# Head loop of an mLSTM mixer: side projections spread evenly, late output gates applied at the end, broadcast rows fetched through DRAM

**Profiler page.** How to read it: one execution, slowest core, us unless ns; L and a number is a source line. 1 busy time by engine, 2 the same in 40 slices (tenths; PEclk the granted TensorE clock), 3 DMA queues, 4 the chain that set the end, 5 groups by cost and what they waited for, 6 DMA issues and landing times.

```text
span 2691.0 us, 38118 instructions
## 1 busy us (share of the span) xinstructions
PE 2336.5 (87%) x16872; PEld 1520.1 (56%) x16872; DVE 744.4 (28%) x1501; ACT 369.2 (14%) x837; POOL 26.1 (1%) x48
## 2 busy tenths in 40 slices
PE   8999999989999999899989997888799876656564
PEld 6788688477886884445545555554454543323322
DVE  1201472022014730534443221222211441101111
ACT  1211000012210000225433000000102320000000
POOL 0000000000000000000000000000000000000000
PEclk9999999999999999999989999999999988878777
DMA  8443786453436873300044999999910078999996
GB/s 296 153 145 126 242 290 219 146 199 130 152 125 230 286 249 128 135 0 1 1 188 160 423 426 426 426 426 427 381 68 0 0 302 365 427 427 427 428 427 283
DMA packets 165415, 651.84 MB, mean 242 GB/s; under 512 B 7846, under 2 KB 55298, under 8 KB 140290
## 3 DMA queue, kind: packets, MB, share of 16 engines
q1 hardware_dynamic: 161680, 639.66, 61.1%
q0 software_dynamic: 3056, 8.79, 1.0%
q10 hardware_dynamic: 514, 0.94, 0.1%
HBM read 648.27 MB, written 1.08 MB: 241 GB/s over the span
## 4 chain that ended last, share of the span: by engine, by line
PE 55%; issue 28%; DMA 12%; DVE 3%; ACT 1%; DVEq 0%; POOL 0%; SPq 0%; ACTq 0%; POOLq 0%
PE psum L2012 11%; DMA ring<-in_moe_w_up 9%; PE psum L1856 8%; PE psum L1933 6%; PE psum L2028 5%; PE psum L464 4%; PE psum L661 4%; PE psum L1921 3%; PE psum L588 2%; PE psum L456 2%; DMA ring<-in_moe_w_gate 2%; PE psum L678 1%; PE psum L1834 1%; PE psum L1882 1%; DMA ring<-in_moe_w_down 1%
## 5 line engine op out<-in xcount | busy, mean ns | idle before, releaser
L661 PE MATMUL psum<-ring,arena 128*32 128x256 f32 x5952 | 390.9, 419 | 168.7 <-DMA ring<-in_moe_w_up 83.6
L661 PEld LDWEIGHTS psum<-ring,arena 128*32 128x32 f32 x5952 | 212.4, 119 | 343.1 <-issue 143.7
L2012 PE MATMUL psum<-ht,ring 128*128 128x256 f32 x1408 | 311.1, 382 | 2.1 <-ACT ht L2068 2.1
L2012 PEld LDWEIGHTS psum<-ht,ring 128*128 128x128 f32 x1408 | 267.4, 191 | 44.4 <-issue 9.1
L678 PE MATMUL psum<-ring,lnp 128*32 128x256 f32 x3072 | 194.5, 408 | 69.2 <-DMA ring<-in_moe_w_down 63.8
L464 PE MATMUL psum<-ring,ht 128*128 128x512 f32 x448 | 195.0, 594 | 0.0
L678 PEld LDWEIGHTS psum<-ring,lnp 128*32 128x32 f32 x3072 | 104.5, 116 | 158.5 <-DMA ring<-in_moe_w_down 50.6
L1419 DVE TENSOR_TENSOR arena<-psum,gb_moe 32x512 f32<-32x512 f32 (+1 forms) x128 | 70.9, 554 | 373.6 <-PE psum L678 372.3
L1933 PE MATMUL psum<-ht,ring 128*128 128x256 f32 x768 | 166.7, 380 | 0.0
L1933 PEld LDWEIGHTS psum<-ht,ring 128*128 128x128 f32 x768 | 146.3, 190 | 20.3 <-issue 1.0
L2028 PE MATMUL psum<-ring,arena 128*128 128x512 f32 x352 | 151.6, 593 | 1.9 <-DVE arena L2309 1.9
(11 more groups left out here) (350 smaller groups left out, 1933.5 us busy)
## 6 DMA issues: line engine op xcount, KB each, us to landing
ring<-in_moe_w_gate SPq DMA_DIRECT2D x64, 2048.0 KB
ring<-in_moe_w_down SPq DMA_DIRECT2D x64, 2048.0 KB
ring<-in_moe_w_up SPq DMA_DIRECT2D x60, 2048.0 KB
ring<-in_w_in SPq DMA_DIRECT2D x52, 1024.0 KB
ring<-in_ada_w SPq DMA_DIRECT2D x48, 1024.0 KB
ring<-in_w_ffn_gate SPq DMA_DIRECT2D x22, 1024.0 KB
ring<-in_w_ffn_up SPq DMA_DIRECT2D x22, 1024.0 KB
ring<-in_w_ffn_down SPq DMA_DIRECT2D x20, 1024.0 KB
```

The lines of the kernel that those rows point to most:

```text
L661: last = mm(bank[32 * j:32 * j + 32, SPLIT * m:SPLIT * m + SPLIT], x_four[:, k, e % 4, SLOTS * m:SLOTS * m + SLOTS], row[:, SPLIT * j:SPLI ...
L2012: last = mm(bank[:, SEQ * u:SEQ * u + SEQ], slot[:, k, SEQ * u + P * h:SEQ * u + P * h + P], xT[:, k, :], start=k == 0, stop=k == KT - 1)
```

**Starting point.**

| what | value |
|---|---|
| time, median of 3 runs | 2691.89 us (2689.46 to 2693.79) |
| profiled execution, its own time | 2692.8 us |
| its span | 2691.0 us |
| TensorE matmul busy | 2336.5 us (87%), 16872 instructions |
| VectorE busy | 744.4 us (28%) |
| ScalarE busy | 369.2 us (14%) |
| mean granted TensorE clock | 0.948 |
| DMA | 651.84 MB, mean 242 GB/s |

**Reference program.**

```python
def second_block(x, c, ctx, c_ctx, ...):
    for i in range(2):
        mod_l = jnp.split(c_lat @ ada_w[i] + ada_b[i], 6, axis=-1)
        mod_c = jnp.split(c_con @ ada_w[i] + ada_b[i], 6, axis=-1)
        h_lat = modulate(rmsnorm(x, norm_mix_g[i]), mod_l[0], mod_l[1])
        h_ctx = modulate(rmsnorm(ctx, norm_mix_g[i]), mod_c[0], mod_c[1])
        o_ctx, o_lat = mlstm_mixer(...) if i == 0 else retention_mixer(...)
        x = x + mod_l[2] * o_lat                       # gate rows, one per stream
        x = x + mod_l[5] * expert_choice_ffn(modulate(rmsnorm(x, ...)), ...)
        ...                                            # the same for ctx in layer 0
    return rmsnorm(x, final_norm_g)

# mLSTM, 8 heads, two directions, per head and direction (chunked in the reference):
#   dmat[i, j] = cumf[i] - cumf[j] + ig[j]   (j before i),  m[i] = running maximum
#   w[i, j]    = (q[i] . k[j]) * exp(dmat[i, j] - m[i])
#   h[i]       = (w @ v)[i] / max(|sum_j w[i, j]|, exp(-m[i]))
def finish(y, o):                                      # y: heads of both directions, summed
    y = y * lax.rsqrt(jnp.mean(y * y, axis=-1, keepdims=True) + EPS)
    y = y.reshape(b_, t_, h_ * d_) * norm_g * jax.nn.sigmoid(o)
    return y @ w_out
```

**Patch.**

1. The side tiles are dealt out as two beside head 0, one beside each of heads 1 to 7, and the last one behind the loop.
2. The running-maximum rows are stored to DRAM once and read back broadcast to 128 partitions, one head at a time into two alternating buffers, by DMAs of GpSimd; the `mb` products and ScalarE's copies of them go.
3. The output gates of heads 4 to 7 go to a buffer of their own (`o_late`) and are multiplied in at the end; the heads themselves are written straight to `og`.
4. The gate rows `gb` are read broadcast from DRAM in both mixers; the bias is added to them in the two layers of the first block (four small VectorE additions per layer), and the `gbc` products, ScalarE's copies and VectorE's diagonals of the mixers go.
5. The weights lie in the ring slots of the third and fourth panel, so `w_out` goes to the slots of the first two.
6. Of the output projection's first tile, the first four of eight blocks are done before the last four blocks are transposed.

```diff
-BESIDE0 = {0: [("o", 0, 2), ("o", 0, 3)], 1: [("v", 1, 0)], 2: [("v", 1, 1)], 3: [("v", 1, 2), ("v", 1, 3)],
-           4: [("o", 1, 0), ("o", 1, 1)], 5: [("o", 1, 2), ("o", 1, 3)]}
+BESIDE0 = {0: [("o", 0, 2), ("o", 0, 3)], 1: [("v", 1, 0)], 2: [("v", 1, 1)], 3: [("v", 1, 2)], 4: [("v", 1, 3)],
+           5: [("o", 1, 0)], 6: [("o", 1, 1)], 7: [("o", 1, 2)]}
+BEHIND0 = [("o", 1, 3)]
...
-    for m in range(2):
+    for m in (2, 3):
         banks.release[banks.stage_panels["mix0"][0] + m] = (banks.full("mix0", ("h", HEADS - 1, 3)), 0, 0)
...
-    wbuf = [[ring[:, m, 0:1280], ring[:, m, 1280:2560]] for m in range(2)]
+    wbuf = [[ring[:, m, 0:1280], ring[:, m, 1280:2560]] for m in (2, 3)]
+    o_late = view(gb_moe[:, :, :].rearrange("p a b -> p (a b)"), 4, HALF)
-    m_neg = view(lnp[:, 1, :], 2, HALF)
+    m_neg = [view(lnp[:, 1, :], 2, HALF), view(arena[:, 14880:15904], 2, HALF)]
+    head_rows = nc.dram_tensor("head_rows", (64, HALF), F32, kind="Internal").ap()
... gpsimd
+        pool.wait_ge(Q["rows_ready"], 1)
+        pool.dma_start(head_rows, lf_rows[0:64, :]).then_inc(rows_saved, 16)
+        pool.wait_ge(rows_saved, 16)
+        by_head = head_rows.rearrange("(o d r) t -> o d r t", o=1, d=2)
+        for h in range(HEADS):
+            if h == 1:
+                pool.wait_ge(pe_done, banks.full("mix0", ("aT",)))
+            elif h:
+                pool.wait_ge(Q["exp_w_ready"], h - 1)
+            pool.dma_start(m_neg[h % 2], by_head[:, :, h, :].to_broadcast([P, 2, HALF])).then_inc(rows_in[h % 2], 16)
+        pool.wait_ge(pe_done, banks.full("mix0", ("o", 1, 3)))
+        for s in (CTX, LAT):
+            pool.dma_start(gb[:, s, :], mods_rows[0, 1 - s:2 - s, 0:D].to_broadcast([P, D])).then_inc(gb_in, 16)
... tensor
-                for d in range(2):
-                    bank = open_bank(pe, "mix0", ("mb", h, d))
-                    r = 32 * d + h
-                    mm(bank, ident[0:64, r:r + 1].to_broadcast([64, P]), lf_rows[0:64, :], start=True,
-                       stop=True).then_inc(pe_done, 1)
...
-            if h == HEADS - 1:
-                gate_rows_bcast("mix0", (CTX, LAT), 0)
...
+        beside("mix0", BEHIND0)
+        def turn_heads(ks):
+            pe.wait_ge(Q["og_ready"], 1 + ks[0] // 4)
+            for k in ks:
+                transposes("mix0", ("yT", k), [og[:, t, P * k:P * k + P] for t in range(4)])
+            for k in ks:
+                wait_emptied(pe, "mix0", ("yT", k))
... project_out
+            if layer == 0:
+                turn_heads(range(4))
             slots = [panel(0, HALF), panel(0, HALF)]
+            if layer == 0:
+                for n in range(2):
+                    bank = open_bank(pe, stage, ("wo", n, first))
+                    for k in range(4):
+                        mm(bank, lhs[:, k, 0:P], slots[n][:, k, :], start=k == 0, stop=False)
+                    begun.append(bank)
+                turn_heads(range(4, KT))
... scalar
+        def gate_out(n, t):
+            dst = o_late[:, t, :] if n else og[:, t, 0:HALF]
+            take("mix0", ("o", n, t), dst, ACT.Sigmoid)
...
-                if h:
-                    act.wait_ge(Q["mdiag_ready"], 2 * h)
-                    act.wait_ge(Q["exp_w_ready"], h)
-                for d in range(2):
-                    take("mix0", ("mb", h, d), m_neg[:, d, :])
+                act.wait_ge(rows_in[h % 2], 16 * (h // 2 + 1))
...
+        for kind, n, t in BEHIND0:
+            gate_out(n, t)
-        for k in range(0, KT, 2):
+        for k in (0, 1, 2, 3, 4, 6):
             take("mix0", ("yT", k), qk[:, k, :])
... vector
+        def late_gain(t):
+            wait_emptied(dve, "mix0", ("o", 1, t))
+            step(TTo(o_late[:, t, :], o_late[:, t, :], lnp[:, 0, HALF:D], ALU.mult))
...
-                o = og[:, :, DV * (h - 1):DV * h]
-                step(TTo(o, o, y, ALU.mult))
-            if h == 6:
-                dve.wait_ge(pe_done, banks.full("mix0", ("o", 1, 3)))
-                diagonals("mix0", 0, 2, (CTX, LAT))
+                if h <= 4:
+                    o = og[:, :, DV * (h - 1):DV * h]
+                    step(TTo(o, o, yt[:, (h - 1) % 2], ALU.mult))
+            if h >= 6:
+                late_gain(h - 6)
...
         scale_heads(6, 8, 2)
+        late_gain(3)
+        for t in range(4):
+            ins = TTo(og[:, t, HALF:D], og[:, t, HALF:D], o_late[:, t, :], ALU.mult)
+        step(ins)
+        V.memset(spot(4), 0.0).then_inc(Q["og_ready"], 1)
-        for k in range(1, KT, 2):
+        for k in (5, 7):
...
```

More of the change, by code:

```diff
@@ L191, in plan_second @@
         if h < HEADS:
-            mix0 += [("mb", h, 0), ("mb", h, 1), ("s", h, 0), ("s", h, 1), ("s", h, 2)]
+            mix0 += [("s", h, 0), ("s", h, 1), ("s", h, 2)]
         for key in BESIDE0.get(h, ()):
             mix0 += [key] + [R] * (key[2] == 3)
-        if h == HEADS - 1:
-            mix0 += [("gbc", s, n) for s in (CTX, LAT) for n in range(2)]
         if h:
             mix0 += [("h", h - 1, i) for i in range(4)]
-    mix0 += [("yT", k) for k in range(KT)]
+    mix0 += BEHIND0 + [R] + [("yT", k) for k in range(KT)]
     mix0 += out_steps(range(4))
     banks.plan("mix0", mix0)
-    for m in range(2):
+    for m in (2, 3):
         banks.release[banks.stage_panels["mix0"][0] + m] = (banks.full("mix0", ("h", HEADS - 1, 3)), 0, 0)
@@ L216, in plan_second @@
             mix1 += [key] + [R] * (key[2] == 3)
-        if h == HEADS - 1:
-            mix1 += [("gbc", LAT, n) for n in range(2)]
         if h:
@@ L286, in second_block @@
     ss, rs = st[:, 0:4], st[:, 4:8]
-    mods_ffn, bias_ffn, gain_ffn = S["mods_ffn"], S["bias_ffn"], S["gain_ffn"]
+    mods_ffn, gain_ffn = S["mods_ffn"], S["gain_ffn"]
     hT = view(ht[:, :], KT, 2 * SEQ)
@@ L290, in second_block @@
     lflat = lnp[:, :, :].rearrange("p a b -> p (a b)")
+    gb_moe = sb("gb_moe", [P, STREAMS, D])
     qk = view(arena[:, 0:4096], KT, 2 * SEQ)
@@ L302, in second_block @@
     yt = view(arena[:, 13856:14880], 2, 4, DV)
-    wbuf = [[ring[:, m, 0:1280], ring[:, m, 1280:2560]] for m in range(2)]
+    wbuf = [[ring[:, m, 0:1280], ring[:, m, 1280:2560]] for m in (2, 3)]
+    o_late = view(gb_moe[:, :, :].rearrange("p a b -> p (a b)"), 4, HALF)
     wg32, wg = view(arena[:, 15936:16192], KT, 32), view(lnp[:, 1, :], KT, P)
-    m_neg = view(lnp[:, 1, :], 2, HALF)
-    aT = view(ring[:, 0, 2560:2816], 4, 64)
+    m_neg = [view(lnp[:, 1, :], 2, HALF), view(arena[:, 14880:15904], 2, HALF)]
+    head_rows = nc.dram_tensor("head_rows", (64, HALF), F32, kind="Internal").ap()
+    aT = view(ring[:, 2, 2560:2816], 4, 64)
     em = view(arena[:, 16160:16320], 4, 40)
@@ L310, in second_block @@
     gb = view(ht[:, 0:2048], STREAMS, D)
-    gate_diag = view(ht[:, 2048:4096], 4, 4, P)
     res_tmp = view(ht[:, 3072:4096], 2, HALF)
@@ L315, in second_block @@
     x_four = view(arena[:, 0:2048], KT, 4, 64)
-    gb_moe = sb("gb_moe", [P, STREAMS, D])
     y_four = view(arena[:, 2048:4096], STREAMS, D)
@@ L360, in second_block @@
     Q = {n: sem(n) for n in names}
+    gb_in = sem("gb_in")
+    mods_rows = S["mods_rows"]
+    rows_saved, rows_in = sem("rows_saved"), [sem(f"rows_in_{b}") for b in range(2)]
     side_in = [sem(f"side_in_{h}") for h in range(2)]
@@ L433, in gpsimd @@
         pool.dma_start(arena[:, 14848:15360], K["rope"]).then_inc(Q["ret_loaded"], 16)
+        pool.wait_ge(pe_done, banks.full("mix1", ("g", 1, 3)))
+        pool.dma_start(gb[:, LAT, :], mods_rows[1, 0:1, 0:D].to_broadcast([P, D])).then_inc(gb_in, 16)
         pool.wait_ge(Q["gain_free"], 2)
@@ L558, in project_out @@
             base = 4 * layer
+            begun = []
+            if layer == 0:
+                turn_heads(range(4))
             slots = [panel(0, HALF), panel(0, HALF)]
+            if layer == 0:
[5 more added lines that the diff above has]
+                turn_heads(range(4, KT))
             def raw_T(t, m):
@@ L580, in project_out @@
                         route(logits, tiles[:-1], range(KT))
-                    bank = open_bank(pe, stage, ("wo", n, t))
-                    for k in range(KT):
+                    bank = begun[n] if begun and t == first else open_bank(pe, stage, ("wo", n, t))
+                    for k in range(4 if begun and t == first else 0, KT):
                         if k == 4 and n == 0 and t != first:
@@ L608, in moe @@
             transposes(stage, ("afT",), [aff2[:, t, :] for t in range(TT)])
-            gate_rows_bcast(stage, src, 4 if layer == 0 else 10)
+            gate_rows_bcast(stage, src, 4 * layer)
             bank = open_bank(pe, stage, ("idx0",))
@@ L753, in tensor @@
             beside("mix1", BESIDE1.get(h, ()))
-            if h == HEADS - 1:
-                gate_rows_bcast("mix1", (LAT,), 8)
             if h:
@@ L777, in gate_diag_of, with head_out @@
     def gate_diag_of(stage):
-        return gate_diag if stage.startswith("mix") else view(lflat[:, 0:2048], 4, 4, P)
+        return view(lflat[:, 0:2048], 4, 4, P)
```

(80 more changed lines are left out.)

7 lines of the change are left out of this document (removed).

**Effect.** Change in run time: -1.5%.

The changed kernel took 2653.49 us (median of 4 runs, 2651.05 to 2655.42) where the kernel before took 2692.84 us beside it: ratio 0.9849, 95% interval [0.9832, 0.9866], or 39.4 us less. A second set of runs gave 2657.91 us (2656.28 to 2658.33) against 2693.11 us: ratio 0.9876 [0.986, 0.9893], or 35.2 us less. The forecast was 2667 us, range 2657 to 2680.

A forecast was written before the change was run, and what follows sets the result against it. TensorE was taken to bound the early heads, VectorE and ScalarE the late; evening out ends the loop at 1334 instead of 1361.4 us, less about 3 behind it: 24 us, plus 1.7, less about 1, giving 2667 us, range 2657 to 2680.

The forecast's parts named there:

- TensorE paces the evenly dealt loop, at 14.15 us a turn: First mixer's head loop: without maximum rows and one of two side tiles, TensorE's turn is 14.15 us, close to 13.75.
- In the last heads, which have no side tiles, the old loop went at the pace of VectorE and ScalarE, with TensorE idle between: First mixer, from head 6 on: VectorE and ScalarE by turns set the pace, 13.75 us a turn, and TensorE idles.
- The 13.75 us given for a turn of the other engines: First mixer's late heads: a turn of 16.26 us between two normalizations, less a 2.51 us gain product thought only that head's.
- The old loop ended at 1361.4 us: First mixer of the kernel before: the last product was read as ending at 1361.4 us, against 1334 us forecast after the change.
- Table reloads and late gain products add 5 us: First mixer's loop: ScalarE's function tables alternating in heads 5 to 7, and late gain products, move its end from 1329 to 1334.
- Behind the loop some 3 us are lost, to late gating and ScalarE's copies, net of the part projection: First mixer, between last product and output projection: the 20.8 us there before should stretch by about 3 us net.
- The maximum rows cost TensorE 1.77 us in a turn: First mixer's loop: taking the maximum rows off TensorE saves 1.77 us in a turn.
- Two gate-row products less give 1.7 us in the second mixer: Second mixer: dropping two gate-row products gives some 1.7 us.
- The additions in the first block cost 1 us: First block: the added additions take about 1 us of the gain back.
- The trip through memory may bind (the rival, 40 us a broadcast): First mixer: at 40 us a broadcast, six heads wait some 9 us more each, ending about 2723 us; slower given 0.04.
- The gain of the mixer reaches the end: Experts behind the mixer: paced by DMA, but their loads start from slots TensorE frees, so the gain reaches the end.

**Why the prediction was wrong.**

The direction was right, by a mechanism that the runs bear out, and the size was too small: 25 us forecast, 39.4 us measured in the first set and 35.2 in the second.

The main cause of the gain is the even dealing of the side tiles over the heads of the first mixer. With the old dealing put back alone the kernel took 2675.79 us against 2657.91 us for the changed kernel on the same chip: 17.9 of the 35.2 us; its head loop took 21.5 us longer and the stretch behind the loop 5.1 us less. With the products and copies of the maximum rows put back alone it cost 9.6 us (2667.52 us), with both put back 26.0 us (2683.94 us). The other 9.2 us are the rest of the change together, which was not taken apart. In the traces the head loop of the first mixer, from its first scores (before: its first maximum rows) to the end of the last head's product, went from 157.6 to 124.0 us.

The step that failed first is the reading of where the old loop ended: the row taken for the last product was the one before it, which hid 4.4 us of the gain. Between the profiled executions before and after, 39.2 us apart, 14.1 us are missing in the forecast, whose terms give 25.1 unrounded: 6.9 at the loop's end, 0.6 behind it, 2.3 in the second mixer, 4.6 in the second experts and 1.0 for the first block, less 1.3 in the first experts. Step by step:

- **TensorE paces the evenly dealt loop, at 14.15 us a turn.** Right: it took 14.30 us a turn without a gap.
- **In the last heads, which have no side tiles, the old loop went at the pace of VectorE and ScalarE, with TensorE idle between.** Right: the kernel before waited 5.04 and 2.62 us there, and with the old dealing put back TensorE waited 4.36 and 5.55 us. A further cost stood in no step: TensorE was slower behind the waits. With the old dealing put back, its granted clock was 0.67 to 0.75 in the windows around and behind them, between its levels of 2.4 and 1.2 GHz, and the two last products took 6.89 and 7.47 us for 4.63 and 4.73; in the kernel before, four instructions of scores took 3.78 us behind the wait of 5.04 us, for 1.88 in earlier heads. This did not spoil the sum, which took the old loop's end from the trace. That TensorE runs at half its clock after it has idled is also what the Trainium skill says, "TensorE: Matmul & The Clock Gate", Part 1; the scores' factor of two agrees. The 13.75 us given for a turn of the other engines left out a gain product of 2.51 us as belonging to one head; the trace has it in two (at 1244.48 and 1327.49 us). No sum used that figure.
- **The old loop ended at 1361.4 us.** This step failed: that row is the end of head 6's product. In the trace the product of the last head ended at 1365.83 us. The gain at the loop's end was set at 1361.4 - 1334 = 27.4 us and was 1365.8 - 1331.5 = 34.3 us; 4.4 of the missing 6.9 us are this misread mark.
- **Table reloads and late gain products add 5 us.** Mis-sized: 2.26 us. ScalarE loaded function tables, 1.28 us each, in heads 5 to 7, but TensorE had its tiles meanwhile and ran without a gap until it waited 2.26 us ahead of the last product. These 2.7 us make up the other 2.5, as an earlier start (0.9 us) and slightly longer turns (0.15 us each) nearly cancel. The load's 1283 ns is the figure of the Trainium skill, "ScalarE: Activation LUTs", What ACT_TABLE_LOAD costs, and the trace agrees.
- **Behind the loop some 3 us are lost, to late gating and ScalarE's copies, net of the part projection.** The size was nearly right, 2.4 us (81.3 against 79.0 us from the last product to the end of the output projection), by luck: the cause was another. With the old dealing put back, and with it no tile behind the loop, but with late gating and part projection kept, that stretch took 76.2 us, 2.8 less than in the kernel before. The tenth side tile, which the change moves behind the loop, stood in no term of the sum; it cost 5.1 us there, and the rest of the change gained.
- **The maximum rows cost TensorE 1.77 us in a turn.** Right for the turn that the forecast was worked out from, and too much for eight heads: put back, they cost 9.6 us, not 14, as in heads 1, 3 and 5 they ran side by side with scores.
- **Two gate-row products less give 1.7 us in the second mixer.** Mis-sized: 2.4 us at the end of its head loop, where TensorE had also waited 5.99 us for VectorE's diagonals ahead of them. The whole stage gained 4.0 us; the other 1.6 are the same instructions taking less time, with no cause shown.
- **The additions in the first block cost 1 us.** Not seen, and too small to be: the mixer's loop began at 1208.2 us in the profile before and between 1207.2 and 1211.9 us in the five profiles with the additions.
- **The trip through memory may bind (the rival, 40 us a broadcast).** It did not: a broadcast landed 5.1 us after its issue (median), and those of heads 2 to 7 were issued 16 to 21 us before TensorE began the head's scores.
- **The gain of the mixer reaches the end.** Right: the first experts took 446.8 us before and 448.2 and 446.1 us in the changed kernel's two profiles, the second experts 462.8 us before and 458.2 and 461.2. The 3.0 us between those last two are the last two groups of products, which ran faster in the first profile: a difference between two executions of one kernel, which the forecast could not have, and part of the 39.2 us.

Two lines of DMA issues (KB each, median us to landing) and two groups of VectorE (busy us, mean ns, idle time before) from the changed kernel's first mixer show what the trip through memory cost:

```profile
lnp<-head_rows POOLq DMA_DIRECT2D x4, 512.0 KB, 5.1
arena<-head_rows POOLq DMA_DIRECT2D x4, 512.0 KB, 5.1
```

```profile
L1245 DVE TENSOR_TENSOR arena<-lnp,const 128x512 f32<-128x512 f32 x8 | 5.2, 688 | 3.6 <-DMA lnp<-head_rows 3.5
L1245 DVE TENSOR_TENSOR arena<-arena,const 128x512 f32<-128x512 f32 x8 | 5.2, 688 | 0.1
```

VectorE waited 3.5 us for such rows in all, for head 0 (to 1213.69 us), while TensorE was busy with the first tiles.

**What to carry to other kernels.**

Where one engine has spare work that can go anywhere, and a loop's turns are bound now by it and now by a chain of other engines, deal that work out so that each turn has as much as the chain leaves room for, up to the last turn. Count in what idling costs TensorE afterwards, in slower products, and not only the gap. Give everything that is moved a term where it lands: the tile moved behind the loop had none, and cost 5.1 us there. And before a row is taken as the end of a stage, count its instructions against what the stage must have: the row taken here held 28 of the 40 instructions of one head's product, and another head's 40 followed.

**What was not expected of the hardware.**

- Two products with 64 rows each, one from partitions 0 to 63 and one from 64 to 127, ran side by side: with the maximum rows put back on TensorE, their instructions and those of the scores started 0.01 us apart in head 1, and the eight together took as long (1.8 us) as the four of the scores do alone. The maximum rows lie in the lower half, the scores of odd heads in the upper one, so the rows cost nothing in head 1, about 0.8 us in heads 3 and 5, where the last scores then waited for VectorE, and 1.7 us in even heads. The Trainium skill, "TensorE: Matmul & The Clock Gate", Part 3, says that matmuls in different row groups of the array overlap; the trace agrees.
- In the experts' stage, which waits for DMA, TensorE's granted clock rises and falls: 0.69 to 0.91 in stretches of 40 us of the second experts before. What that does to the end of the program differs between executions of the same kernel: the last eight instructions took 3.70 us in one and 5.40 us in the other.
